# Sixteen first modulation units with places of their own, shared by two engines as they arrive

## The chip, the cores and the metric

One core of a Trainium2 chip runs the whole kernel. The metric is device time in microseconds of one execution: the median of some runs, with the lowest and highest. Times inside an execution are counted from its first instruction, as the profile counts them.

## The reference, cut to what matters

Two transformer parts follow one another over 256 tokens of width 1024. The change touches only the very beginning of the first part: the modulation of the first feed-forward layer, for the tokens (`lat`, conditioned by `c`) and for 256 context tokens (`cx`, conditioned by `c_ctx`).

```python
def _rms(t, g):
    t32 = t.astype(jnp.float32)
    y = t32 * lax.rsqrt(jnp.mean(t32 * t32, axis=-1, keepdims=True) + NORM_EPS)
    return y.astype(t.dtype) * g

def _modulate(t, g, shift, scale):
    return _rms(t, g) * (1 + scale) + shift

def _swiglu(h, w13, w2):
    gte, up = jnp.split(h @ w13, 2, axis=-1)
    return (jax.nn.silu(gte) * up) @ w2
...
        mod = (jax.nn.silu(c) @ mod_w[i] + mod_b[i]).reshape(bsz, 3, 3, 1, D_MODEL)
        modc = (jax.nn.silu(c_ctx) @ mod_w[i] + mod_b[i]).reshape(3, 3, D_MODEL)
        lat = lat + 0.5 * mod[:, 0, 2] * _swiglu(_modulate(lat, norm_g[i, 0], mod[:, 0, 0], mod[:, 0, 1]), ffn_w13[i, 0], ffn_w2[i, 0])
```

`mod_w[0]` has 9 x 1024 columns. The first 2048 of them give the first shift and the first scale; they are the sixteen units of this study, 128 columns (512 KB) each. The other units are loaded and summed during the feed-forward layers and are not touched.

## The kernel before, in words

Features lie on the 128 partitions, in eight tiles `k`; the 512 columns are 256 context tokens and 256 tokens. Each engine has a program of its own, written out by hand, and the engines meet at semaphores. TensorE's products in full precision are three passes over parts: every weight unit of 128 x 1024 arrives in one of four slots of `raw`, ScalarE copies it to `high` (rounded), VectorE or GpSimd subtracts to `low` (the rest, `low_parts`, line 1840), and `take()` on TensorE waits until `low` is ready. An input tile likewise has a high part (ScalarE, `shift`, line 1389) and a low part (VectorE, `split`, line 2079).

The start, before the change: SyncE issues the vectors, the condition row, units 0 to 7 into the eight places of `mod_raw`, the constants, context and x; then it waits, place by place, until a unit has been used, loads units 8 to 15 into the same places, and issues the first four weight units of `w13`. TensorE spreads the two condition rows over the partitions (line 901, in PSUM), ScalarE takes their Silu into `cond_rows`, and the sums over a unit are made in one of two ways: by TensorE (`mod_products`, line 913, three units of each eight, eight products of two columns each) or by VectorE (line 2039, five of each eight, for two streams each). VectorE adds the bias (lines 2050 and 2053).

For the mean square, ScalarE squares the eight tiles of x (line 1355), TensorE adds them with a matrix of ones (line 933), ScalarE copies the resulting row, and TensorE turns it into columns (line 939). ScalarE takes the root, VectorE the reciprocal (`invert`), and TensorE spreads it over 128 x 512 (`norm_scale`, line 694). `stay_busy` then issues fillers whose result nobody reads. VectorE scales (line 1817), ScalarE shifts, VectorE splits, tile after tile.

The first feed-forward layer begins with `project_first`: TensorE takes all four weight units, and in the first half of the tiles (`k` 0 to 3) multiplies each input tile with all four as soon as it is there (lines 720 and 721, its low part at 725). The second half goes unit after unit (lines 617 to 619). Everything after that is a stream of weight units, in loops.

## Time and profile before

| what | value |
| --- | --- |
| median of three runs | 3571.95 us (3570.09 to 3575.18) |
| profiled execution | 3568.15 us |
| its span, first to last instruction | 3566.4 us |
| TensorE busy | 3538.0 us, 99% |
| VectorE, ScalarE, GpSimd busy | 2577.1, 1583.6 and 1010.7 us |
| mean granted TensorE clock | 0.998 |
| HBM traffic over the span | 191 GB/s |

A busy TensorE says that products follow one another, not that they are the useful ones, and not at which clock. The profile's clock is the share of 2.4 GHz that was granted; 0.50 is 1.2 GHz. A matrix product in 32-bit floats (not the three-part one) is two passes, and each pass is a row of the profile.

### The profile page before, as it was taken

To read this page: it belongs to the slowest core of one execution; us is meant where nothing else is said; L and a number is where in the kernel's file an instruction comes from. 1 tells how busy PE (TensorE), PEld (TensorE's weight loads), DVE (VectorE), ACT (ScalarE), POOL (GpSimd) and SP (SyncE) were. 2 spreads that over 40 slices of the span, in tenths; PEclk is the share of its full clock that TensorE was granted. 3 is DMA by queue.
4 is the path that set the end of the run, shared out by engine and by line. 5 is a ranking of instruction groups with operands and counts; after the bars stand their busy time and mean duration, and the time that the engine had idled before them with its cause. 6 is when DMAs were issued, how large, how long until landed. Compare 5 with 4: busy or idle time off the path is not lost.

```text
span 3566.4 us, 65562 instructions
## 1 busy us (share of the span) xinstructions
PE 3538.0 (99%) x22726; PEld 3255.9 (91%) x22726; DVE 2577.1 (72%) x4719; ACT 1583.6 (44%) x2206; POOL 1010.7 (28%) x430
## 2 busy tenths in 40 slices
PE   9999999999999999999999999999999999999999
PEld 7888888888888889999999999888899999998887
DVE  7868787867784466665379667888753697668887
ACT  3222323223322355456555555444465655554443
POOL 0000000000000000036688777000167787770000
PEclk9999999999999999999999999999999999999999
DMA  7555444554453333664567666777755576667776
GB/s 257 190 160 173 159 145 139 171 180 155 158 169 109 100 95 121 198 217 136 152 202 239 220 220 224 258 252 255 245 163 161 156 245 218 220 226 250 253 251 214
DMA packets 203269, 682.50 MB, mean 191 GB/s; under 512 B 22497, under 2 KB 24673, under 8 KB 193889
## 3 DMA queue, kind: packets, MB, share of 16 engines
q1 hardware_dynamic: 174162, 570.31, 50.1%
q10 hardware_dynamic: 28944, 109.98, 8.9%
q8 instruction: 106, 1.74, 0.2%
q14 instruction: 57, 0.47, 0.0%
HBM read 643.50 MB, written 36.70 MB: 191 GB/s over the span
## 4 chain that ended last, share of the span: by engine, by line
PE 93%; DVE 3%; DMA 1%; ACT 1%; issue 1%; SPq 0%; DVEq 0%; ACTq 0%
PE bank L617 29%; PE bank L619 28%; PE bank L618 28%; PE bank L1258 2%; PE bank L875 1%; DVE low L1840 1%; DMA acts_in<-acts_spill 1%; PE bank L853 1%; PE bank L720 0%; PE bank L721 0%; PE bank L725 0%; PE bank L665 0%; DMA x<-in_x 0%; PE bank L865 0%; PE bank L672 0%
## 5 line engine op out<-in xcount | busy, mean ns | idle before, releaser
L578 POOL TENSOR_TENSOR low<-raw,high 128x1024 fp32r<-128x1024 f32 x426 | 1010.5, 2379 | 2206.4 <-ACT high L1342 2176.7
L1342 ACT ACTIVATE high<-raw 128x1024 fp32r<-128x1024 f32 x1040 | 1092.1, 1056 | 1212.6 <-PE bank L619 866.3
L617 PE MATMUL bank<-h_lo,high 128*128 128x256 f32 (+1 forms) x4080 | 1249.6, 306 | 5.0 <-DVE sb_v L2251 1.6
L618 PE MATMUL bank<-h_hi,high 128*128 128x256 f32 (+1 forms) x4080 | 1246.0, 305 | 0.0
L619 PE MATMUL bank<-h_hi,low 128*128 128x256 f32 (+1 forms) x4080 | 1246.0, 305 | 0.0
L617 PEld LDWEIGHTS bank<-h_lo,high 128*128 128x128 f32 x4080 | 779.7, 191 | 39.8 <-issue 4.0
L618 PEld LDWEIGHTS bank<-h_hi,high 128*128 128x128 f32 x4080 | 779.7, 191 | 32.7 <-issue 0.7
L619 PEld LDWEIGHTS bank<-h_hi,low 128*128 128x128 f32 x4080 | 779.8, 191 | 32.0
L1840 DVE TENSOR_TENSOR low<-raw,high 128x1024 fp32r<-128x1024 f32 x618 | 739.8, 1219 | 24.0 <-ACT high L1342 22.6
L617 PE MATMUL bank<-low,weighed_hi 128*128 128x512 f32 x1024 | 389.0, 380 | 1.7 <-DVE weighed_lo L1840 1.6
L618 PE MATMUL bank<-high,weighed_hi 128*128 128x512 f32 x1024 | 388.1, 379 | 0.0
L619 PE MATMUL bank<-high,weighed_lo 128*128 128x512 f32 x1024 | 388.1, 379 | 0.0
L1946 DVE CUSTOM_DVE_ANT_0 late_junk<-late_raw,cond_rows 128x1024 f32<-128x1024 f32 x256 | 313.3, 1224 | 6.6
L617 PE MATMUL bank<-up_lo,high 128*128 128x512 f32 (+1 forms) x768 | 272.9, 355 | 1.5 <-DVE up_lo L1840 1.5
L618 PE MATMUL bank<-up_hi,high 128*128 128x512 f32 (+1 forms) x768 | 272.8, 355 | 0.0
L619 PE MATMUL bank<-up_hi,low 128*128 128x512 f32 (+1 forms) x768 | 272.8, 355 | 0.0
L1685 ACT ACTIVATE acts_out<-bank 128x256 f32<-128x256 f32 x256 | 98.3, 384 | 328.7 <-PE bank L619 328.6
L617 PEld LDWEIGHTS bank<-low,weighed_hi 128*128 128x128 f32 x1024 | 193.5, 189 | 32.2 <-issue 4.9
L619 PEld LDWEIGHTS bank<-high,weighed_lo 128*128 128x128 f32 x1024 | 193.5, 189 | 27.5
L618 PEld LDWEIGHTS bank<-high,weighed_hi 128*128 128x128 f32 x1024 | 193.5, 189 | 27.1
L2535 DVE TENSOR_TENSOR weight_of<-bank,weight_of 128x512 f32 x128 | 88.5, 691 | 152.3 <-ACT weight_of L1719 151.2
L1887 DVE SCALAR_TENSOR_TENSOR x<-bank,mod,x 128x256 f32<-128x256 f32 (+1 forms) x136 | 60.7, 480 | 164.5 <-PE bank L619 163.2
(339 smaller groups left out, 4547.3 us busy)
## 6 DMA issues: line engine op xcount, KB each, us to landing
raw<-in_experts SPq DMA_DIRECT2D x512, 512.0 KB, 3.4
raw<-in_w SPq DMA_DIRECT2D x176, 512.0 KB, 4.1
late_raw<-in_mod_late ACTq DMA_DIRECT2D x64, 1024.0 KB, 4.9
acts_spill<-acts_out ACTq DMA_DIRECT2D x128, 256.0 KB, 2.3
acts_in<-acts_spill SPq DMA_DIRECT2D x128, 256.0 KB, 3.6
raw<-in_w_in SPq DMA_DIRECT2D x56, 512.0 KB, 4.2
raw<-in_w SPq DMA_DIRECT2D x64, 384.0 KB, 3.2
raw<-in_w SPq DMA_DIRECT2D x64, 320.0 KB, 3.6
```

Source lines behind the costliest of these rows:

```text
L578: pool.tensor_tensor(low[:, col], raw[:, col], high[:, col].bitcast(f32), ALU.subtract)\
L617: pe.matmul(out, a[0], b[1], start=start, stop=False, **more)
L618: pe.matmul(out, a[0], b[0], start=False, stop=False, **more)
L619: return pe.matmul(out, a[1], b[0], start=False, stop=stop, **more)
L853: mm = pe.matmul(score_bank(n)[:, 0:keys], q(h, j, qt), k(h, j), start=(j == 0), stop=(j == nk - 1))
L1258: mm = pe.matmul(out, hot_rows[:, 1 + g % 2, q, :], hot_gated[:, g % 2, q].rearrange("p a n -> p n a"), start=True, stop=True)
L1342: act.activation(high[:, slot * UNIT:(slot + 1) * UNIT], raw[:, slot * UNIT:(slot + 1) * UNIT], ACT.Copy)\
L1685: act.activation(by_halves(acts_out[:, j % 4, :]), unpaired(ps[j % 2][:, 0:TOK]), ACT.Gelu)\
L1840: return dve.tensor_tensor(lo, whole, hi.bitcast(f32), ALU.subtract)
L1887: ins = dve.scalar_tensor_tensor(out=out, in0=bank, scalar=mod[:, bass.ds(j * 2 + col, 1)], in1=old, op0=ALU.mult, op1=ALU.add)
L1946: dve.tensor_tensor_reduce(out=late_junk, in0=late_raw[:, (2 * slot + u) * UNIT:(2 * slot + u + 1) * UNIT], in1=cond_rows[:, stream, :], s ...
L2535: dve.tensor_tensor(out, sums[:, 1], out, ALU.add).then_inc(S["spread_copied"], 1)
```

## The change

The sixteen units each get a place (`mod_unit`: eight in `mod_raw`, eight in `mod_raw_late`, where the high and low parts of the first input will lie later), so that SyncE issues all loads without a wait, with the condition row first, and context and x after the fourth unit. TensorE and VectorE take eight units each, listed by arrival; VectorE reads the spread condition rows from PSUM, where ScalarE now leaves the Silu, and ScalarE copies them to `cond_rows` after the last sum. GpSimd adds the eight squares into one tile, and TensorE sums that over the partitions straight into four columns. Fillers `stay_warm` stand between TensorE's units; units 13, 14 and 15 lie around `norm_scale`, and the gains of the last three tiles are made in the middle of the first normalisation (`last_mods`). The first four weight units are made ready one by one between the tiles and taken in turns (`FIRST_TURNS`).

```diff
-MOD_TILE = [3, 0, 4, 5, 1, 6, 2, 7]
-MOD_BY_PE, MOD_BY_DVE = (1, 4, 6), (0, 2, 3, 5, 7)
+MOD_TILE = [3, 0, 4, 5, 6, 1, 7, 2, 0, 3, 1, 4, 2, 5, 6, 7]
+MOD_BY_PE, MOD_BY_DVE = (1, 5, 7, 9, 11, 13, 14, 15), (0, 2, 3, 4, 6, 8, 10, 12)
+MOD_AHEAD = 4
+MOD_BANK = [0] * 8 + [1] * 5 + [6] * 3
+FIRST_TURNS = [(0, (0, 1)), (1, (0, 1)), (0, (2, 3)), (1, (2, 3)), (2, (0, 1, 2, 3)), (3, (0, 1, 2, 3))]
...
+        mod_raw_late = arena(2 * KD * 512).take("mod_raw_late", 8 * UNIT)
+        mod_unit = [(mod_raw, mod_raw_late)[n // 8][:, n % 8 * UNIT:(n % 8 + 1) * UNIT] for n in range(EARLY)]
...
+            sp.dma_start(cond_row, io["cond_rows"]).then_inc(row_loaded, 16)
             sp.dma_start(vecs, io["vecs"]).then_inc(cond_loaded, 16)
-            sp.dma_start(cond_row, io["cond_rows"]).then_inc(cond_loaded, 16)
-            for s in range(8):
-                mod_load(s, s)
+            mod_load(0, MOD_AHEAD)
             sp.dma_start(consts[:, :], io["consts"]).then_inc(x_loaded, 16)
             sp.dma_start(x1[:, :, CTX], io["ctx"]).then_inc(x_loaded, 16)
             sp.dma_start(x1[:, :, LAT], io["x"]).then_inc(x_loaded, 16)
-            for s in range(8):
-                if s in MOD_BY_PE:
-                    sp.wait_ge(S["mod_used_pe"], by_pe.next())
-                else:
-                    sp.wait_ge(S["mod_used_dve"], by_dve.next())
-                mod_load(s, 8 + s)
-            for s in range(SLOTS):
+            mod_load(MOD_AHEAD, EARLY - 2)
+            issue(io["w13"][0])
+            mod_load(EARLY - 2, EARLY)
+            for s in range(1, SLOTS):
                 issue(io["w13"][s])
...
+            pool.memset(picked, 1.0).then_inc(S["ones_ready"], 1)
+            pool.wait_ge(S["squared"], T["squared"].next())
+            for k in range(1, KD):
+                pool.wait_ge(S["squared"], T["squared"].next())
+                if k > 1:
+                    pool.wait_ge(S["gathered"], T["gathered"].next())
+                pool.tensor_tensor(squares1[:, 0, :], squares1[:, 0, :], squares1[:, k, :], ALU.add).then_inc(S["gathered"], 1)
...
+                if staged:
+                    for n, tiles in FIRST_TURNS:
+                        if n == len(w):
+                            w.append(take())
+                        for k in tiles:
+                            if n == 0:
+                                wait("normed", per_tile)
+                            a, b = parts(n, k)
+                            pe.matmul(banks[n], a[0], b[0], start=(k == 0), stop=False)
+                            pe.matmul(banks[n], a[1], b[0], start=False, stop=False)
+                        for k in tiles:
+                            if n == 0:
+                                wait("split")
+                            a, b = parts(n, k)
+                            pe.matmul(banks[n], a[0], b[1], start=False, stop=False)
...
+            def stay_warm(n, cols=512):
+
+                for _ in range(n):
+                    pe.matmul(ps[7][:, 0:cols], picked[:, 0, 0:P], picked.rearrange("p a t -> p (a t)")[:, 0:cols],
+                              start=True, stop=True)
+
             wait("ones_ready")
-            pe.wait_ge(cond_loaded, 32)
+            stay_warm(2)
+            pe.wait_ge(row_loaded, 16)
...
-            mod_products(0)
+            mod_product(1)
+            stay_warm(4)
+            for n in (5, 7, 9):
+                mod_product(n)
+                stay_warm(1, TOK)
+            mod_product(11)
             pe.wait_ge(x_loaded, 48)
...
+            wait("gathered", KD - 1)
+            T["squared"].next(KD)
+            for c in range(4):
+                mm = pe.matmul(ps[7][:, c:c + 1], squares1[:, 0, c * P:(c + 1) * P], ones[:, 0:1], start=True, stop=True)
+            mm.then_inc(S["summed"], 1)
+            mod_product(13)
             norm_scale(both, alone=False)
-            stay_busy(FILL_FIRST, 6)
-
-            wait("mod_added", 2)
-            hidden_layer(both)
+            mod_product(14)
+            mod_product(15)
...
-                act.activation(cond_rows[:, s, :], ps_pairs[1 + s][:, :], ACT.Silu).then_inc(S["cond_ready"], 1)
+                act.activation(ps_pairs[1 + s][:, :], ps_pairs[1 + s][:, :], ACT.Silu).then_inc(S["cond_ready"], 1)
...
+            act.wait_ge(S["mod_used_dve"], JUNK + 2 * len(MOD_BY_DVE))
...
+            keep_cond(0)
+            first_high(0)
+            keep_cond(1)
...
+            for stream in range(2):
+                wait("cond_ready")
+                for n in MOD_BY_DVE[:2]:
+                    mod_sum(n, stream)
+            for n in MOD_BY_DVE[2:]:
+                for stream in range(2):
+                    mod_sum(n, stream)
...
+            invert(4)
+            wait("mod_used_pe", 2)
...
+            first_gain(0, 10)
+            dve.memset(idle[:, 12:13], 0.0).then_inc(S["vectors_ready"], 1)
+
+            def last_mods():
+
+                wait("cond_ready", 2)
+                wait("mod_used_pe", 3)
+                mod_biased(26, ps[6][:, 26:32])
+                settle()
+                first_gain(10, 16)
...
-            ffn(0, 0, both, two, (0, HALF), inverted=True, last_low=True, then=(0, 1))
+            ffn(0, 0, both, two, (0, HALF), inverted=True, then=(0, 1),
+                ahead={1: lambda: low_parts(1), 3: lambda: low_parts(1), 4: lambda: low_parts(1), 5: last_mods, 6: lambda: low_parts(1)})
```

## Rows read from the trace of the kernel before

**Rows 1.** The page's first part: busy time, share of the span and instructions.

```profile
PE 3538.0 (99%) x22726; PEld 3255.9 (91%) x22726; DVE 2577.1 (72%) x4719; ACT 1583.6 (44%) x2206; POOL 1010.7 (28%) x430
```

**Rows 2.** Timeline of TensorE to 45: start, us, engine, line, operation, count.

```profile
3.50 7.16 PE L901 MATMUL bank<-cond_row,picked 1*128 1x512 f32 x8 [3.50 <-DMA cond_row<-in_cond_rows]
10.59 10.40 PE L913 MATMUL bank<-cond,mod_raw 128*128 128x2 f32 x48
22.25 8.87 PE L933 MATMUL bank<-h,consts 128*128 128x512 f32 x16 [1.26 <-ACT h L1355]
30.96 1.84 PE L913 MATMUL bank<-cond,mod_raw 128*128 128x2 f32 x16
32.73 1.05 PE L939 MATMUL bank<-consts,late_junk 1*128 1x1 f32 x8
...
38.45 2.05 PE L694 MATMUL bank<-consts,rms 128*128 128x128 f32 x8
...
42.80 0.49 PE L720 MATMUL bank<-h_hi,high 128*128 128x512 f32 x1 [0.17 <-issue]
```

**Rows 3.** The chain of waits, one piece: start, us, what.

```profile
49.99 0.86 PE bank L725 x4
```

**Rows 4.** Timeline of ScalarE, 20 to 64; idle time before, with its releaser.

```profile
21.48 4.27 ACT L1355 ACTIVATE h<-x 128x512 f32<-128x512 f32 x8 [8.45 <-DMA x<-in_x]
...
33.24 1.06 ACT L1481 ACTIVATE high<-raw 128x1024 fp32r<-128x1024 f32 x1 [1.49 <-DMA raw<-in_w]
...
38.29 1.06 ACT L1481 ACTIVATE high<-raw 128x1024 fp32r<-128x1024 f32 x1 [0.18 <-DMA raw<-in_w]
...
41.12 0.91 ACT L1389 ACTIVATE h_hi<-h,mod 128x256 fp32r<-128x256 f32 x2 [1.77 <-DVE h L1817]
...
61.32 0.60 ACT L1414 ACTIVATE act_out<-bank 128x512 f32<-128x512 f32 x1 [1.40 <-PE bank L619]
```

**Rows 5.** Timeline of VectorE to 56, columns as before.

```profile
8.34 1.22 DVE L2039 CUSTOM_DVE_ANT_0 mod_junk<-mod_raw,cond_rows 128x1024 f32<-128x1024 f32 x1 [4.61 <-ACT cond_rows L1472]
...
12.20 1.22 DVE L2039 CUSTOM_DVE_ANT_0 mod_junk<-mod_raw,cond_rows 128x1024 f32<-128x1024 f32 x1 [0.34 <-DMA mod_raw<-in_mod_w]
...
22.85 1.22 DVE L2039 CUSTOM_DVE_ANT_0 mod_junk<-mod_raw,cond_rows 128x1024 f32<-128x1024 f32 x1 [0.90 <-DMA mod_raw<-in_mod_w]
...
33.34 1.22 DVE L2039 CUSTOM_DVE_ANT_0 mod_junk<-mod_raw,cond_rows 128x1024 f32<-128x1024 f32 x1
...
40.54 0.87 DVE L1817 SCALAR_TENSOR_TENSOR h<-x,gain,bank 128x256 f32<-128x256 f32 x2 [0.69 <-PE bank L694]
41.33 1.22 DVE L1840 TENSOR_TENSOR low<-raw,high 128x1024 fp32r<-128x1024 f32 x1
42.47 0.86 DVE L1817 SCALAR_TENSOR_TENSOR h<-x,gain,bank 128x256 f32<-128x256 f32 x2
...
44.83 0.87 DVE L2079 SCALAR_TENSOR_TENSOR h_lo<-h,mod,h_hi 128x256 fp32r<-128x256 f32 x2
```

**Rows 6.** Stretches: length, TensorE's busy time, granted clock, DMA share, GB/s.

```profile
34.00:36.00 2.00, 2.00 (x20) 1.00 1.03 394
36.00:38.00 2.00, 2.00 (x11) 0.51 0.83 256
42.00:43.00 1.00, 0.83 (x4) 0.56 0.97 406
1312.00:1314.00 2.00, 2.00 (x13) 0.66 0.49 195
```

**Rows 7.** GpSimd's subtractions: ns min/median/max, first and last start.

```profile
L578 POOL TENSOR_TENSOR low<-raw,high x426: 2348/2379/2421, 1568.6 to 3215.0; 128x1024 fp32r<-128x1024 f32 x142
```

**Rows 8.** Timeline of TensorE at the second normalisation.

```profile
388.42 1.16 PE L694 MATMUL bank<-consts,rms 128*128 128x128 f32 x8
```

**Rows 9.** Timeline of TensorE, head sums of the attention.

```profile
1308.58 3.63 PE L982 MATMUL bank<-consts,qk_squares 128*128 128x1 f32 x32
```

More of the change, by code:

```diff
@@ L69 @@
 FILL_TILE = {512: (8, 6), 256: (4, 6)}
-FILL_FIRST = 5
 HIDDEN = -1e30
@@ L703, in norm, with project_first @@
                 norm_scale(cols)
-            def project_first(outs, rhs, per_tile=1):
-                w = [take() for _ in outs]
+            def project_first(outs, rhs, per_tile=1, staged=False):
+                w = [] if staged else [take() for _ in outs]
                 def parts(n, k):
@@ L905, in _, with mod_product @@
             both = slice(0, 512)
[L907 to L917 removed]
+            def mod_product(n):
+                pe.wait_ge(mod_full[n], 16)
+                bank, col = ps[MOD_BANK[n]], n // 8 * 2 * KD + 2 * MOD_TILE[n]
+                for k in range(KD):
+                    mm = pe.matmul(bank[:, col:col + 2], mod_unit[n][:, k * P:(k + 1) * P], cond_v[:, k, :],
+                                   start=(k == 0), stop=(k == KD - 1))
+                mm.then_inc(S["mod_used_pe"], 1)
             def hidden_layer(cols):
@@ L1502, in _ @@
             late_load(0, 0)
-            hidden_layer(0, 0, both, two, (0, HALF))
+            hidden_layer(0, 0, both, two, (0, HALF), behind=first_high)
             roots(both)
@@ L1813, in norm @@
                 for k in range(KD):
-                    if last_low and k == 1:
-                        low_parts(1)
+                    if ahead and k in ahead:
+                        ahead[k]()
                     for c, g in gains(k):
@@ L2056, in _, with mod_sum @@
-            dve.wait_ge(S["mod_added"], 2 + EARLY // 8)
+            def mod_sum(n, stream):
+                half, u = n // 8, sum(m // 8 == n // 8 for m in MOD_BY_DVE if m < n)
+                junk = T["mod_used_dve"].n % JUNK
+                dve.wait_ge(mod_full[n], 16)
+                dve.wait_ge(S["mod_used_dve"], T["mod_used_dve"].next())
+                dve.tensor_tensor_reduce(out=mod_junk[:, junk * UNIT:(junk + 1) * UNIT], in0=mod_unit[n],
+                                         in1=ps_pairs[1 + stream][:, :], scale=1.0, scalar=0.0, op0=ALU.mult, op1=ALU.add,
+                                         accum_out=mod_sums[:, half, 2 * u + stream:2 * u + stream + 1])\
+                    .then_inc(S["mod_used_dve"], 1)
@@ new lines, in mod_biased, with first_gain @@
+            def mod_biased(first, sums):
+                c = slice(first, first + sums.shape[-1])
+                mark(dve.tensor_tensor(mod[:, c], sums, vecs[:, c.start + V_MODB:c.stop + V_MODB], ALU.add))
+            def first_gain(first, last):
+                mark(dve.scalar_tensor_tensor(out=gain[:, first:last], in0=mod[:, 2 * KD + first:2 * KD + last], scalar=1.0,
+                                              in1=vecs[:, V_NORMG + first:V_NORMG + last], op0=ALU.add, op1=ALU.mult))
+                settle()
@@ L2081, in split @@
                     ins.then_inc(S["split"], 1)
-                if not first.get("kept_low"):
+                if not first.get("kept_low") and not first.get("ahead"):
                     make_gain(layer, sub)
```

106 lines of the change are left out of this document (35 added, 71 removed).

## The prediction

> **What bounds the kernel now.** I read the page's busy times first. TensorE is busy 3538.0 of 3566.4 us [rows 1], so only the time before it first runs without a gap can be won, unless its work shrinks, and the diff leaves that work alone. The timeline of TensorE [rows 2] shows where the gapless part begins: the first product of the first feed-forward starts at 42.80. The four tiles of `project_first` are 96 products of 0.215 us (four in 0.86 [rows 3]), 20.7 us; ScalarE sees the third end at about 61.2 [rows 4], so the fourth, 12 products on, ends at 63.8. From there both kernels do the same. The question is only when that fourth tile ends afterwards: **63.8 before**.
>
> Read backwards from 42.80 [rows 2]: eight passes of `norm_scale` from 38.45 (2.05 us) and ten fillers; before them two modulation units on TensorE, the transposed sum, one unit, and eight ones-products over the squares from 22.25 (8.87 us), which waited for x at 21.48 [rows 4]. VectorE meanwhile takes 20 sums of 1.22 us from 8.34 to 34.56 [rows 5].
>
> The granted clock [rows 6] is 1.00 (2.4 GHz) at 34 to 36, 0.51 (1.2 GHz) at 36 to 38 and 0.56 at 42 to 43. It fell 5 us after the wide products had ended at 31.0, while TensorE was fully busy with products of two columns, and rose some 4.4 us after 38.45. The half level shows in paces too: 48 passes of three units take 10.40 us (3.5 a unit), 16 passes 1.84 (1.8 a unit) at full level [rows 2]. The 16 passes from 22.25 (8.87 us) are about 4.6 at 0.86 and the rest at 0.43, so that rise came 4.0 us after their start.
>
> **Transfers.** The queue is never idle, and the bytes ahead of each transfer decide. Unit 5 lands at 12.20, unit 8 at 22.85 [rows 5], the first weight unit at 33.24 and the fourth at 38.29 [rows 4]; eight 512 KB transfers from 22.85 to 33.24 are 1.30 each. From unit 5 to x at 21.48 are 9.3 us, less 2.6 for units 6 and 7: constants, context and x take 6.7. In the new order unit 3 lands at 12.20 - 2.6 = 9.6, x at 16.3 and unit n (4 to 13) at 16.3 + 1.3(n - 3): unit 5 at 18.9, 11 at 26.7, 12 at 28.0, 13 at 29.3. The first weight unit follows at 30.6, units 14 and 15 at 31.9 and 33.2, and the other weights where they were, up to 38.3. Dropping the queue's waits thus brings x forward by 5 us and the last modulation units not at all. `late_load` now goes out near 33.6 in place of 38.3; its 1 MB costs at most two such transfers, 2.6 us, on the last weights, which have that slack below.
>
> **VectorE.** It now has 16 sums. The spread rows reach it from TensorE: the two `stay_warm` products (four passes at 0.86) start when GpSimd's memset is done. No row has a 512-column memset; it lies between its 0 and the 2.4 us of a two-input pass over 1024 columns [rows 7], and I take 0.8, so 1.6 to 5.1, and then the eight spread passes (7.2 us [rows 2]) to 12.1. The second stream's rows are ready 1.2 us later, units 0, 2 and 3 are done by 18.0, and from unit 4 (17.6) on each pair of sums (2.4) fits the 2.6 between two of its units. So unit 12 decides: 28.0 + 2.4 = 30.4, reciprocal 30.6, biases and gain by 31.3. In1 from PSUM I cost at nothing: the scaling, with in1 there, and the split, with all in SBUF, both take 0.87 a pair [rows 5]; were each sum 0.1 longer, the last two would add 0.2.
>
> **GpSimd.** ScalarE's eight squares (4.27 us [rows 4]) run from 16.4, so the seven adds can begin at 17.5. A 128x1024 subtraction takes GpSimd 2.38 us [rows 7]; half the columns is 1.2, with 0.15 for its own semaphore: done at 26.9. Bounds: 1.2 and 2.5 each, 25.9 to 35.0. The Trainium skill, GPSIMD Engine Reference, § 4.1 Engine selection, speaks against this move: two-input elementwise work is about twice as slow there as on VectorE. The trace agrees (2.38 against VectorE's 1.22 for the same subtraction). By that rule TensorE, which did this sum before, should keep it; by the rows it needs the result only at 29.4, so the slower engine has 2.4 us of cover.
>
> **TensorE.** Spread to 12.1, unit 1 at half level to 15.6, four wide `stay_warm` products: 4.0 us until the clock rises, then 3.4 passes, 21.1. Now it is behind the transfers: unit 5, a filler of two short passes (0.43), 7, filler, 9, filler, 11 take 4 x 1.75 + 1.3, to 29.4; the four column sums 1.0 (as the eight narrow passes from 32.73 [rows 2]), unit 13 to 32.1, `norm_scale` 1.0 (1.16 at full level with the last one's end [rows 8], against 2.05) to 33.1. VectorE's first scaled tile starts at **T0 = 33.2**; before it was 40.54 [rows 5].
>
> **From T0 on.** Before, the four tiles ended 23.3 after T0. Now VectorE has more in this chain: three more low parts lie in it (1.14 each, 41.33 to 42.47), and `last_mods` (some 0.6). With 0.79 for each pair of scalings (40.54 to 41.33) or splits [rows 5] in the new order, split(1) ends at T0 + 5.1, low part 1 at 6.2, split(3) at 10.5, low part 3 at 13.8, split(7) at 17.8. ScalarE's three moved high parts (1.06) and its shifts (0.91 a tile [rows 4]) stay ahead. TensorE, in turns, can do 16 products before split(3) and from there 80 without a gap (17.2): end at T0 + 27.8. Before, all weights were waited for but ready. The turns are thus no saving here: 7.3 won at T0, 4.5 given back.
>
> Units 14 and 15 lie behind `norm_scale` in TensorE's order, with the first tile queued behind them. At full level they end at T0 + 3.5 and cost nothing: the end is 61.0, 2.8 gained. The last wide filler ends at 27.6, and after it come only columns of one and two until 32.1. Elsewhere too the clock fell after such a stretch: 32 one-column passes from 1308.58 (3.63 us [rows 9]), clock 0.66 from 1312 to 1314 [rows 6]. If it falls around `norm_scale`, the two units take 7.0, the tiles start at T0 + 6.9 at half level, 4.0 us give 9 products, and the other 87 take 18.7: T0 + 29.6, that is 62.8, 1.0 gained. I take 62.3, **1.5 us gained**, nearer to the second.
>
> **Rivals.** *The clock falls while the units still arrive* (the other side). The fillers are short. If the clock is down by 25, unit 9 takes 3.5 and its filler 0.9: 29.8; unit 11 33.3, sums 34.7, unit 13 38.2, `norm_scale` 40.2; T0 = 40.3 and, with 14 and 15 at half level, the end 69.9: 6.1 lost. If it rose already at 5.1, spread and `stay_warm` would be over at 13.8 and TensorE would wait 5.1 us for unit 5; down from there, the same count gives T0 = 42.6 and 72.2: 8.4 lost. It decides if the clock is lost before unit 11. Against it: the fillers break up the narrow work every 2.2 us, and no fall in the trace has wide work that near. The Trainium skill, TensorE: Matmul & The Clock Gate, Part 1, calls the half level the default that activity releases; the paces at 3.50 and 10.59 agree.
>
> *GpSimd is late.* It decides from 2.4 us on. At the upper bound (35.0) TensorE's sum ends at 36, unit 13 at 37.8, T0 is 38.9 and the end 66.7 to 68.5: 2.9 to 4.7 lost. For: nothing in the trace lets GpSimd compute before 1568. Against: its 426 subtractions lie within 2348 to 2421 ns [rows 7]. The Trainium skill, GPSIMD Engine Reference, § 2.1 Instruction dispatch, has the first call to a freshly loaded kernel pay about 6 us; by that estimate the adds end at 32.9 and the end is near 64.6 to 66.4. No row here shows it.
>
> *It does what it says in full.* The clock rises early and holds, TensorE waits for data alone: unit 13 at 31.0, T0 = 32.1, end 59.9, 3.9 gained. No row lets T0 come before unit 12 and its sums, 31.8. So a gain of more than 4.3 has no room.
>
> **How the numbers follow.** The profiled execution took 3568.15 us (span 3566.4), 3.8 below the median 3571.95, within the runs' 3570.09 to 3575.18. The sum gives 3568.15 - 1.5 = 3566.65; carried to the median, **3570.4**. Chances: forecast (1.0 to 2.8 gained) 0.55, gain in full 0.15, clock lost 0.20, GpSimd late 0.10. On the median the cases give 3569.1 to 3571, 3568.1, 3578 to 3580.3 and 3574.9 to 3576.7; with the runs' own 2 us the range is **3566.5 to 3577.5**, which leaves out most of the clock's case. Two tenths of a per cent, about what a measurement of this kernel can tell from no change, is 7.1 us; the gain can't reach it but by the runs' scatter, and the loss only in the second form of the clock's case: faster 0.07, same 0.82, slower 0.11.
>
> **What would show it.** In the profile of the changed kernel: x at about 16.3 and the sixteenth sum at 30.4; the seventh GpSimd add near 27; granted clock 1.00 from about 20 to 32; the first scaled tile at 33.2; TensorE gapless from about 44 and the fourth tile's end at 62.3. The forecast is wrong if the clock reads 0.5 between 22 and 30, if the adds end after 29.4, or if the stretch behind the fourth tile is no longer the same.

## The result, and the profile after

The changed kernel takes 3575.47 us (median of 22 runs, 3572.94 to 3578.51), the kernel before 3570.59 (22 runs, 3567.15 to 3575.18): a ratio of 1.0014, 95% interval 1.0008 to 1.0020. The prediction was 3570.4, a small gain; it is a small loss of about 5 us, inside the stated range but on the other side of the kernel before. The profiled execution took 3574.61 us, its span is 3572.8.

The page's first part after, answering to [rows 1]:

```profile
PE 3546.5 (99%) x22750; PEld 3263.7 (91%) x22750; DVE 2573.2 (72%) x4710; ACT 1585.3 (44%) x2207; POOL 1021.0 (29%) x438
```

TensorE's share is still 99%, though it is busy 8.5 us longer: the share doesn't show that products run slower, only their paces do. Timeline of TensorE after, to 46 (columns as in [rows 2]):

```profile
5.03 7.19 PE L929 MATMUL bank<-cond_row,picked 1*128 1x512 f32 x8
12.15 3.57 PE L940 MATMUL bank<-cond,mod_raw 128*128 128x2 f32 x16
15.59 6.14 PE L920 MATMUL bank<-picked 128*128 128x512 f32 x8
21.57 1.84 PE L940 MATMUL bank<-cond,mod_raw 128*128 128x2 f32 x16
23.27 0.68 PE L920 MATMUL bank<-picked 128*128 128x256 f32 x2
...
26.00 2.15 PE L940 MATMUL bank<-cond,mod_raw_late 128*128 128x2 f32 x16
28.01 1.20 PE L920 MATMUL bank<-picked 128*128 128x256 f32 x2
29.01 3.41 PE L940 MATMUL bank<-cond,mod_raw_late 128*128 128x2 f32 x16
32.28 1.85 PE L963 MATMUL bank<-consts,h 128*128 128x1 f32 x8
33.99 3.55 PE L940 MATMUL bank<-cond,mod_raw_late 128*128 128x2 f32 x16
37.40 2.06 PE L700 MATMUL bank<-consts,rms 128*128 128x128 f32 x8
39.25 6.83 PE L940 MATMUL bank<-cond,mod_raw_late 128*128 128x2 f32 x32
45.93 0.77 PE L729 MATMUL bank<-h_hi,high 128*128 128x512 f32 x1
```

Unit 5 (21.57) takes 1.84 us, unit 11 (29.01) 3.41; the same filler takes 0.68 and then 1.20. Nothing is idle in between. The stretches after, answering to [rows 6] (length; busy time of TensorE, its weight loads, VectorE, ScalarE and GpSimd, with counts; granted clock, DMA share, GB/s):

```profile
26.00:28.00 2.00, 2.00 (x17) 2.00 (x16) 1.90 (x5) 0.00 (x0) 1.71 (x3) 0.85 1.03 410
28.00:30.00 2.00, 2.00 (x9) 1.82 (x9) 2.00 (x5) 0.00 (x0) 0.98 (x1) 0.50 1.04 410
...
50.00:52.00 2.00, 2.00 (x8) 1.65 (x7) 1.93 (x8) 0.91 (x2) 0.00 (x0) 0.68 0.57 231
52.00:54.00 2.00, 2.00 (x11) 1.76 (x10) 2.00 (x5) 0.40 (x1) 0.00 (x0) 1.00 0.00 0
```

A mean of 0.85 over 26 to 28 puts the fall from 2.4 to 1.2 GHz at 27.4 (1.4 us at 1.00, 0.6 at 0.50), one of 0.68 over 50 to 52 the rise at 51.3, 5.4 us behind the first wide product. TensorE was busy for 2.00 of 2.00 us when the clock fell. (Ahead of the first change of level in a trace this view prints 1.00 even where the paces are those of the half level, as 3.57 for unit 1; there the paces count.)

ScalarE after (the squares of x, and its end of the third tile), VectorE (last sum, gain, first scaled tile, last split), GpSimd (the seven adds), each from its timeline:

```profile
17.91 4.27 ACT L1380 ACTIVATE h<-x 128x512 f32<-128x512 f32 x8 [3.34 <-DMA x<-in_x]
...
67.06 0.60 ACT L1441 ACTIVATE act_out<-bank 128x512 f32<-128x512 f32 x1 [1.40 <-PE bank L625]
```

```profile
30.94 1.21 DVE L2067 CUSTOM_DVE_ANT_0 mod_junk<-mod_raw_late,bank 128x1024 f32<-128x1024 f32 x1
...
34.81 0.17 DVE L2079 SCALAR_TENSOR_TENSOR gain<-mod,vecs 128x10 f32<-128x10 f32 x1
...
39.49 0.87 DVE L1851 SCALAR_TENSOR_TENSOR h<-x,gain,bank 128x256 f32<-128x256 f32 x2 [4.39 <-PE bank L700]
...
55.45 1.67 DVE L2133 SCALAR_TENSOR_TENSOR h_lo<-h,mod,h_hi 128x256 fp32r<-128x256 f32 x4
```

```profile
19.21 9.78 POOL L590 TENSOR_TENSOR h<-h 128x512 f32<-128x512 f32 x7 [17.94 <-ACT h L1380]
```

The third tile ends for ScalarE at 67.06, before at 61.32 [rows 4]: 5.7 us of the 6.4 by which the span grew, so the loss is made ahead of it. What follows the third tile takes 3505.1 us before and 3505.7 after; over all profiles of this study it lies between 3501.9 and 3510.6, about as wide as the scatter of the runs themselves. So kernels are compared below by two rows of their profiles, the first scaled tile (**T0**) and the third tile's end (**E3**), beside the ratio. The profile before has T0 = 40.54 and E3 = 61.32; after, 39.49 and 67.06.

T0 and E3 come from one execution each, and executions of the same instructions differ. TensorE's program up to T0 is the same in the changed kernel and in two of the runs below (low parts on GpSimd; units 14, 15 short), yet T0 is 39.49, 39.45 and 42.05: in the last the clock rose and fell earlier. A run whose spread of the condition took 3.8 to 4.3 us in place of 7.2 began in this early way and has a star in the table. Differences of 2 or 3 us count only between runs that began alike.

### The profile page after: what moved, and what is told of

Read it like the earlier page. It is cut to its first block, busy times and chain, and to the rows that moved or that the text cites. A ratio compares the mean times of both kernels' runs of the same rounds, so it can differ in the third digit from the quotient of the medians.

```text
span 3572.8 us, 65611 instructions
## 1 busy us (share of the span) xinstructions
PE 3546.5 (99%) x22750; PEld 3263.7 (91%) x22750; DVE 2573.2 (72%) x4710; ACT 1585.3 (44%) x2207; POOL 1021.0 (29%) x438
## 4 chain that ended last, share of the span: by engine, by line
PE 95%; DVE 2%; ACT 1%; DMA 0%; issue 0%; SPq 0%; DVEq 0%; POOL 0%; ACTq 0%; POOLq 0%
PE bank L623 29%; PE bank L625 29%; PE bank L624 29%; PE bank L1283 2%; PE bank L896 1%; PE bank L874 1%; PE bank L940 1%; DMA acts_in<-acts_spill 0%; DVE low L1874 0%; PE bank L671 0%; PE bank L741 0%; PE bank L746 0%; PE bank L742 0%; PE bank L920 0%; PE bank L886 0%
## 5 line engine op out<-in xcount | busy, mean ns | idle before, releaser
L625 PEld LDWEIGHTS bank<-high,weighed_lo 128*128 128x128 f32 x1024 | 193.5, 189 | 27.4
```

What stands on the lines that cost most here:

```text
L625: return pe.matmul(out, a[1], b[0], start=False, stop=stop, **more)
```

## Experiments

Theory C: TensorE's clock falls while the narrow units are worked on, and the half level sets T0 and the start of the tiles. Rivals are named at each run. All edits are to the changed kernel but for the last control; each ratio is to the kernel before as it ran beside that run (its medians there are 3569.8 to 3571.3), so kernels are compared by ratios rather than by medians. The runs with adds of 8 columns, with wide units, with 512 columns and with short units leave out part of the sums; the others compute all.

| kernel | T0 | E3 | median | ratio (95%) |
| --- | --- | --- | --- | --- |
| changed | 39.49 | 67.06 | 3575.47 | 1.0014 (1.0008 to 1.0020) |
| adds of 8 columns * | 42.13 | 68.89 | 3576.98 | 1.0014 (1.0005 to 1.0023) |
| wide fillers | 41.99 | 68.50 | 3577.91 | 1.0015 (1.0006 to 1.0024) |
| wide fillers to the end | 40.50 | 70.42 | 3580.28 | 1.0026 (1.0015 to 1.0037) |
| no fillers * | 40.10 | 66.56 | 3573.60 | 1.0006 (0.9996 to 1.0015) |
| units wide | 33.64 | 59.12 | 3566.55 | 0.9990 (0.9981 to 0.9999) |
| units 5 to 11 wide * | 34.70 | 62.34 | 3567.93 | 0.9992 (0.9983 to 1.0002) |
| condition as weights, 512 columns * | 35.62 | 61.09 | 3566.58 | 0.9987 (0.9978 to 0.9997) |
| units 14, 15 short * | 42.05 | 67.52 | 3573.48 | 1.0007 (0.9997 to 1.0016) |
| low parts on GpSimd | 39.45 | 67.04 | 3576.73 | 1.0016 (1.0006 to 1.0025) |
| three units less, rows in SBUF | 45.57 | 74.84 | 3580.87 | 1.0027 (1.0017 to 1.0037) |
| rows in SBUF alone * | 41.36 | 68.88 | 3576.13 | 1.0019 (1.0009 to 1.0028) |
| three units less, rows in PSUM | 40.33 | 67.23 | 3573.88 | 1.0014 (1.0005 to 1.0023) |
| condition as weights, in full | 36.20 | 62.02 | 3569.19 | 0.9997 (0.9988 to 1.0006) |
| the same, turned early | 33.22 | 59.37 | 3567.37 | 0.9994 (0.9985 to 1.0003) |
| kernel before, units wide | 39.18 | 59.92 | 3568.51 | 0.9994 (0.9985 to 1.0003) |

**Is it GpSimd?** The adds shrink to 8 columns.

```diff
-                pool.tensor_tensor(squares1[:, 0, :], squares1[:, 0, :], squares1[:, k, :], ALU.add).then_inc(S["gathered"], 1)
+                pool.tensor_tensor(squares1[:, 0, 0:8], squares1[:, 0, 0:8], squares1[:, k, 0:8], ALU.add).then_inc(S["gathered"], 1)
```

> GpSimd adds 8 columns in place of 512 in each of its seven adds, so the sum of squares is left out for the rest. Theory C: the column sums on TensorE start where unit 11 ends, 32.3, as before; nothing moves by more than 0.5 us. Theory G: the sums come up to 5 us earlier and the time falls by 3 us or more.

The adds were over at 22 us, and still the column sums began only at 34.91, behind unit 11:

```profile
31.64 3.41 PE L940 MATMUL bank<-cond,mod_raw_late 128*128 128x2 f32 x16
34.91 1.84 PE L963 MATMUL bank<-consts,h 128*128 128x1 f32 x8
```

GpSimd doesn't set T0. That T0 moved by more than the expected 0.5 us has another cause: in this execution the clock rose already during the spread (4.14 us for eight passes, not 7.19) and fell at 21.6, the second form of the clock's rival, T0 = 42.13 against its 42.6. The run with units 14 and 15 short has its adds whole, began the same way and has T0 = 42.05.

**Can fillers hold the clock?** Fillers of 512 columns in place of 256; the same with one behind unit 11 and more behind `norm_scale` and unit 14; none at all.

```diff
-                stay_warm(1, TOK)
+                stay_warm(1)
...
+            stay_warm(1)
...
+            stay_busy(3, 6)
```

```diff
-                stay_warm(1, TOK)
```

> The changed kernel with its three fillers between units 5, 7, 9 and 11 twice as wide (512 columns). Theory C (the clock, lost at 27.4, is what costs): the clock holds some units longer, to about 32 to 34; unit 11 ends near 31, unit 13 near 33.7, the first scaled tile starts near 35 in place of 39.5, units 14 and 15 still run at half level, and the fourth tile ends near 64 to 65 in place of 69.6: 4 to 5 us faster than the changed kernel, about level with the kernel before. Theory G (GpSimd's adds set the first scaled tile): the tile stays at 39 to 40, since the adds end at 29.0 as before, and the time is that of the changed kernel or 1 us more for the wider fillers. Theory D (VectorE's chain with the low parts in it sets the end): T0 comes earlier as in C, but the end follows it at no less than 27.8 us.

> As the run with wide fillers, one more of them behind unit 11, and three 128-column fillers each behind norm_scale and behind unit 14. Theory C: the granted clock reads 1.00 from 20 until the first products; first scaled tile near 35.7, unit 15 ends near 40, the first products run at full level, and the fourth tile ends near 63.5 (T0 + 27.8): 6 us faster than the changed kernel and within 1 us of the kernel before. Theory G: first scaled tile stays at 39 to 40, end 67 or later. Theory D agrees with C here in the end, and adds that TensorE now waits for VectorE between the first products.

> The changed kernel without its three fillers between units 5, 7, 9 and 11. Theory C with fillers too short to matter: the clock falls a little earlier, near 24 to 27, the 1.9 us of the fillers are saved, so the first scaled tile lies between 38.5 and 40.5 and the time within 1.5 us of the changed kernel. If the short fillers do hold the clock for some time, the fall comes some 3 us earlier, the tile near 41 and the time 1 to 2 us more. Theory G: no difference at all, tile at 39.5.

They can't. Each fall is worked out, as above, from the mean clock of the stretch of 2 us in which it lies. With wide fillers the clock held until 27.8, with wide fillers to the end until 30.6. Up to there the two runs issue the same instructions, so these 2.8 us are a difference between executions and not the work of the additional filler. In the second TensorE's timeline reads

```profile
28.43 1.10 PE L920 MATMUL bank<-picked 128*128 128x512 f32 x2
29.38 2.34 PE L940 MATMUL bank<-cond,mod_raw_late 128*128 128x2 f32 x16
31.58 2.06 PE L920 MATMUL bank<-picked 128*128 128x512 f32 x2
```

and each filler costs 0.95 us at full and 1.8 at half level on the way to T0, which came at 41.99 and 40.50 in place of the 35 and 35.7 expected. Without fillers the clock fell at 22.4, yet T0 is only 0.6 later than in the changed kernel, and 2.0 earlier than in the run with adds of 8 columns, which began in the same early way. The ratio is 1.0006 in place of 1.0014, with intervals that overlap: the fillers cost about what the longer full level gives. Fillers of 512 columns every 2.6 us don't hold the clock.

**Does a held clock give the forecast back?** Each unit on TensorE becomes two products of 512 columns; then units 5 to 11 alone, 1 and 13 to 15 narrow again; then all, with the two columns of the condition as the weights (and its four warm products in four different banks). The second and third diffs are to the first.

```diff
-                for k in range(KD):
-                    mm = pe.matmul(bank[:, col:col + 2], mod_unit[n][:, k * P:(k + 1) * P], cond_v[:, k, :],
-                                   start=(k == 0), stop=(k == KD - 1))
+                for k in range(2):
+                    mm = pe.matmul(bank, mod_unit[n][:, k * P:(k + 1) * P], mod_unit[n][:, k * 512:(k + 1) * 512],
+                                   start=True, stop=True)
```

> Each of TensorE's eight modulation units becomes two products of 512 columns (the unit with itself) in place of eight products of two columns: as long at the full level, but wide. This leaves TensorE's half of the modulation sums out. Theory C (the clock falls because narrow products of these units do not keep it up, and each unit then takes 3.5 us instead of 1.8): granted clock 1.00 from about 20 us on, no fall before the feed-forward, first scaled tile at 33 to 35 us instead of 39.49, ScalarE's end of the third tile at 58.5 to 61 instead of 67.06: 6 to 8 us shorter than the changed kernel, 2 to 3 shorter than the kernel before. Rival W (the path is set by the waits on arriving units, the column sums and the rest of the chain, whatever the clock): first scaled tile stays within 1 us of 39.5 and the third tile at 66 to 67.

```diff
-                for k in range(2):
+                for k in range(2 if 1 < n < 13 else KD):
+                    if 1 < n < 13:
...
```

> Units 5, 7, 9 and 11 as two products of 512 columns (their sums are left out), units 1, 13, 14 and 15 narrow as in the change. This makes the state that the prediction assumed: a clock that holds until TensorE has unit 11. Prediction's step: column sums at about 30, first scaled tile at 33 to 34; then the clock falls around norm_scale and units 14 and 15 with the first products run at half level: third tile at 59.5 to 61.5. Rival (the three late units alone suffice to lose the time): the clock falls before norm_scale, unit 13 takes 3.5 us, first scaled tile at 36 or later and third tile at 63 or later.

```diff
-                    mm = pe.matmul(bank, mod_unit[n][:, k * P:(k + 1) * P], mod_unit[n][:, k * 512:(k + 1) * 512],
+                    mm = pe.matmul(bank[0:2, :], cond_v[:, k, :], mod_unit[n][:, k * 512:(k + 1) * 512],
```

> TensorE's eight units as two products of 512 columns, as in the run with wide units, but with the two columns of the condition as the weights and the unit as the moving operand (2 of 128 output rows); this leaves TensorE's half of the modulation sums out. If the clock is held by products that are long, whatever they multiply, it stays at 1.00, the first scaled tile comes at 33 to 35 us and the third tile at 59 to 60.5, and a modulation that is computed so would be worth building. If it is not, the clock falls at 22 to 28 and the first scaled tile comes at 39 to 42.

It does. With all units wide the paces are those of the full level from the end of the warm products on, and the clock reads 1.00; T0 is 33.64 (forecast 33.2), E3 59.12. Of its TensorE timeline, the third filler, unit 11 and `norm_scale`:

```profile
27.38 0.59 PE L920 MATMUL bank<-picked 128*128 128x256 f32 x2
28.12 1.98 PE L940 MATMUL bank<-mod_raw_late 128*128 128x512 f32 x4
32.55 1.05 PE L700 MATMUL bank<-consts,rms 128*128 128x128 f32 x8
```

A unit takes about as long as at full level before (1.8 us), so TensorE's work is not less; the clock is what differs. The second run is the state that the prediction assumed, a clock that falls around `norm_scale`; its TensorE timeline:

```profile
28.36 1.98 PE L941 MATMUL bank<-mod_raw_late 128*128 128x512 f32 x4 [0.15 <-DMA mod_raw_late<-in_mod_w]
...
30.99 1.93 PE L944 MATMUL bank<-cond,mod_raw_late 128*128 128x2 f32 x16
32.78 1.88 PE L700 MATMUL bank<-consts,rms 128*128 128x128 f32 x8
34.45 6.83 PE L944 MATMUL bank<-cond,mod_raw_late 128*128 128x2 f32 x32
```

Unit 13 is still at full level, 14 and 15 (6.83) are not; E3 is T0 + 27.6. Both of its times still miss what was expected (T0 33 to 34, E3 59.5 to 61.5): unit 11 starts at 28.36, behind its transfer, and `norm_scale` already runs in part at half level (1.88; the mean clock over 32 to 34 is 0.75). The third shows that the clock also comes back and holds with weights of two columns, here with 512 columns moving: it had fallen while TensorE waited for unit 5, rose at 25.2 and stayed. With unit 5 at half level, T0 and E3 came 0.6 us behind the ranges expected.

**What sets the end behind T0?** One product of eight for units 14 and 15; and the four low parts on GpSimd.

```diff
-                for k in range(KD):
+                tiles = 1 if n > 13 else KD
+                for k in range(tiles):
...
-                                   start=(k == 0), stop=(k == KD - 1))
+                                   start=(k == 0), stop=(k == tiles - 1))
```

> Units 14 and 15, which lie on TensorE between norm_scale and the first tile, make one product of eight each; this leaves seven eighths of their sums out. Theory C: they cost 6.83 us at the half level in the changed kernel, during which VectorE's tiles are already coming; without them the first product starts at about T0 + 1.5 instead of T0 + 6.4, the clock rises some 4 us after it, and the third tile ends 2 to 3 us earlier than 67.06. Rival D (VectorE's chain of scaled tiles and low parts alone sets the end from T0 on): third tile unchanged within 0.5 us.

```diff
+            for slot in range(SLOTS):
+                low_part(slot)
...
-                ahead={1: lambda: low_parts(1), 3: lambda: low_parts(1), 4: lambda: low_parts(1), 5: last_mods, 6: lambda: low_parts(1)})
+                ahead={5: last_mods})
```

> The first four low parts, which the change put between VectorE's scaled tiles (four times 1.14 us), are made by GpSimd instead. Rival D (VectorE's chain sets the end): the split's last part ends about 4.5 us earlier than 57.1 and the third tile likewise, at about 62.5. Theory C (the half-level start of TensorE sets it): the split ends 4 us earlier but the third tile only 0.5 to 1.5 us earlier, at 65.5 to 66.5.

Both engines are close. With the units short, E3 is T0 + 25.47 in place of T0 + 27.57, 2.1 less, and 7.8 behind the end of VectorE's last split; with all units wide it is also T0 + 25.48 and 7.8. So VectorE's chain alone gives T0 + 25.5, and the two units at half level add 2.1. (T0 itself is 42.05 because the clock rose early and fell at 21.2, so E3 didn't come ahead of 67.06 as expected. Nor did the clock rise some 4 us behind the first product: that was at 44.15, the rise at 52.0, and TensorE waited for VectorE in between.) The low parts on GpSimd moved nothing, E3 67.04, and both expectations failed: VectorE's chain didn't get shorter. Its split of one tile takes longer while GpSimd subtracts (VectorE's timeline, then GpSimd's):

```profile
46.28 4.29 DVE L2135 SCALAR_TENSOR_TENSOR h_lo<-h,mod,h_hi 128x256 fp32r<-128x256 f32 x2
```

```profile
42.76 7.53 POOL L576 TENSOR_TENSOR low<-raw,high 128x1024 fp32r<-128x1024 f32 x3 [4.09 <-ACT high L1515]
```

4.29 us in place of 0.87.

**Less narrow work on TensorE.** Units 13 to 15 to VectorE, no fillers between the units, five products of 128 columns (ten passes) behind `norm_scale`, low parts on GpSimd, the Silu in SBUF as before; then the Silu in SBUF alone; then the three units on VectorE without the other two parts.

```diff
-MOD_BY_PE, MOD_BY_DVE = (1, 5, 7, 9, 11, 13, 14, 15), (0, 2, 3, 4, 6, 8, 10, 12)
+MOD_BY_PE, MOD_BY_DVE = (1, 5, 7, 9, 11), (0, 2, 3, 4, 6, 8, 10, 12, 13, 14, 15)
...
-                act.activation(ps_pairs[1 + s][:, :], ps_pairs[1 + s][:, :], ACT.Silu).then_inc(S["cond_ready"], 1)
+                act.activation(cond_rows[:, s, :], ps_pairs[1 + s][:, :], ACT.Silu).then_inc(S["cond_ready"], 1)
```

> A version drawn from the theory: units 13, 14 and 15 go to VectorE, so that TensorE has five narrow units instead of eight and none between norm_scale and the first tile; no fillers between the units; six wide passes behind norm_scale to bring the clock up; the first four low parts on GpSimd; the spread rows' Silu goes into SBUF as in the kernel before. Theory C: first scaled tile at 37 to 38 us, third tile at 59.5 to 61.5: 5 to 7 us shorter than the changed kernel and 0 to 2 shorter than the kernel before. If VectorE, now with 22 sums, is the bound instead, the sum of unit 13 holds up the gain and the first scaled tile comes at 39 or later: no gain over the kernel before.

> One part of the change undone: the spread rows' Silu writes SBUF, as in the kernel before, and VectorE's sums read both operands from SBUF; all else as changed. Theory S (VectorE and GpSimd slow each other when both read two operands from SBUF, as in the run with three more units on VectorE, where the sums took 2.28 us and the adds 15.66 us in all): from the first add on, the sums take 2.3 us instead of 1.22 and the seven adds end at 34 to 35 us instead of 28.99, so that the column sums start at about 35 instead of 32.28, the first scaled tile comes at 41.5 to 43 and ScalarE's third tile at 69 to 71: 2 to 4 us slower than the changed kernel. Rival (the place of the operand costs nothing, as the prediction had it): all within 0.5 us of the changed kernel.

```diff
-                                         in1=ps_pairs[1 + stream][:, :], scale=1.0, scalar=0.0, op0=ALU.mult, op1=ALU.add,
+                                         in1=ps_pairs[1 + stream][:, :] if n < 13 else cond_rows[:, stream, :], scale=1.0, scalar=0.0, op0=ALU.mult, op1=ALU.add,
```

> A version drawn from the runs so far: units 13, 14 and 15 go to VectorE, the first two behind the gain and the third between its scaled tiles; they read a copy of the rows in SBUF, made by ScalarE before x lands, while the earlier sums read PSUM as in the change; no fillers between TensorE's units; ten narrow-time wide passes behind norm_scale; the low parts stay on VectorE. Theory C (the narrow units at half level are what delays the start): column sums by 34.7, first scaled tile at 37.5 to 38.5 instead of 39.49, TensorE's first product at about 40 to 41 instead of 45.93. From there VectorE's chain sets the end: split ends 19.6 us after the first scaled tile, at 57 to 58, and ScalarE's third tile comes at 64 to 66 instead of 67.06: 1 to 3 us faster than the changed kernel, still 2 or more behind the kernel before (61.32). Rival: the end is TensorE's own work behind its first product; then the third tile comes 4 to 5 us earlier, at 62 to 63.

The first has the latest third tile of all. Four more sums lie ahead of its first scaled tile on VectorE, and its sums and GpSimd's instructions slow each other, which the second run shows by itself (VectorE's timeline, then GpSimd's, rows in SBUF alone):

```profile
18.34 1.22 DVE L2061 CUSTOM_DVE_ANT_0 mod_junk<-mod_raw,cond_rows 128x1024 f32<-128x1024 f32 x1 [3.17 <-DMA mod_raw<-in_mod_w]
...
19.49 2.29 DVE L2061 CUSTOM_DVE_ANT_0 mod_junk<-mod_raw,cond_rows 128x1024 f32<-128x1024 f32 x1
```

```profile
18.35 15.66 POOL L590 TENSOR_TENSOR h<-h 128x512 f32<-128x512 f32 x7 [17.09 <-ACT h L1380]
```

With both operands in SBUF a sum takes 2.29 us while GpSimd adds, and the adds 15.66 us in place of 9.78; with one operand in PSUM 1.22 and 9.78. The Trainium skill, SBUF — State Buffer, "SBUF: two separate sides", says that a VectorE operation with two SBUF inputs and a GpSimd operation that reads SBUF exclude each other for a whole instruction; these rows agree. T0 and E3 of that run, 41.36 and 68.88, come near the 41.5 and 69 expected, but not for the expected reason: they lie within a microsecond of the run with adds of 8 columns, whose clock also fell early. The adds were over at 34.01 and unit 11 at 34.20, so here the contention is just hidden behind TensorE. In the third run I had overlooked that the four sums of units 13 and 14 (35.74 to 40.33) lie ahead of the first scaled tile on VectorE: T0 is 40.33, not 37.5 to 38.5, and E3, 67.23, is that of the changed kernel.

**A version that computes all and holds the clock.** Each unit as two rows: the condition's two columns as the weights, 128 columns of the unit moving. ScalarE copies the rows to SBUF in three pieces, and products with a 2 by 2 identity turn them into columns. Then the turns and `norm_scale` go ahead of unit 13 (the last part of the diff, which is to the first of the two).

```diff
-                    mm = pe.matmul(bank[:, col:col + 2], mod_unit[n][:, k * P:(k + 1) * P], cond_v[:, k, :],
+                    mm = pe.matmul(bank[0:2, col:col + P], cond_v[:, k, :], mod_unit[n][:, k * P:(k + 1) * P],
                                    start=(k == 0), stop=(k == KD - 1))
...
+            def turn_units(bank, first, last, kept):
+                wait("row_kept", kept)
+                for u in range(first, last):
+                    mm = pe.matmul(bank[:, 2 * (u - first):2 * (u - first) + 2], mod_rows[:, u * P:(u + 1) * P], ident[0:2, 0:2],
+                                   start=True, stop=True)
...
-            mod_product(13)
+            turn_units(ps[0], 0, 5, 2)
             norm_scale(both, alone=False)
+            mod_product(13)
```

> TensorE's eight units are computed in full, but with the two columns of the condition as the weights and 128 columns of the unit as the moving operand, so that a unit gives two rows of 128 in eight products; ScalarE copies the rows to SBUF in three pieces, and eight small products with a 2 by 2 identity turn them into columns, five behind unit 13 and three behind the first turn of the first tile. Theory C: the clock holds or comes back, as with units of 512 columns; column sums at 30 to 32 us, first scaled tile at 34 to 36.5 (0.5 to 1 later than with wide units, for the copies and turns), ScalarE's third tile at 59.5 to 62: 5 to 7 us faster than the changed kernel, 0 to 3 faster than the kernel before. If 128 columns with 2 weight columns do not hold the clock, units take 3.5 us, the first scaled tile comes at 40 or later and the third tile at 67 or later.

> As the run with the condition as the weights, which computes all, but the turn of the first five units and norm_scale come ahead of unit 13, the copy of the last three units' rows comes one tile later on ScalarE, and their turn behind the second turn of the first tiles. VectorE waits for unit 13 before its first low half. In the run before it TensorE waited 1.20 us for unit 13's transfer with the turns and norm_scale queued behind it. Theory: turns at 30.8 to 32.0, gain at 32.4, first scaled tile at 33.3 to 33.8 instead of 36.20, ScalarE's third tile at 59 to 60 instead of 62.02: some 2 us shorter than the kernel before (61.32) and 7 shorter than the changed kernel. If VectorE's chain from the first scaled tile is held by units 13 to 15, which now end near 39, the third tile comes at 61 or later.

TensorE's timeline of the second:

```profile
20.21 1.91 PE L942 MATMUL bank<-mod_raw,cond 128*2 128x128 f32 x16 [0.27 <-DMA mod_raw<-in_mod_w]
...
27.89 1.91 PE L942 MATMUL bank<-mod_raw_late,cond 128*2 128x128 f32 x16
29.73 1.05 PE L973 MATMUL bank<-consts,h 128*128 128x1 f32 x8
30.71 1.27 PE L950 MATMUL bank<-consts,late_junk 2*128 2x2 f32 x10
32.02 1.16 PE L700 MATMUL bank<-consts,rms 128*128 128x128 f32 x8
33.11 5.40 PE L942 MATMUL bank<-mod_raw_late,cond 128*2 128x128 f32 x48
```

From unit 5 on all units take 1.9 us or less, `norm_scale` 1.16, and up to there TensorE waits only for transfers. In the first of the two it waited 1.20 us for unit 13 with the turns and `norm_scale` behind; in the second T0 is 33.22 and E3 59.37, 7.7 us ahead of the changed kernel and 1.95 ahead of the kernel before. That T0 is the forecast's 33.2 is chance, since the turns lie ahead of it and unit 13 no longer does. By the medians (3567.37 and 3569.83) the lead over the kernel before is 2.5 us, ratio 0.9994 (0.9985 to 1.0003): its sign isn't certain from the times alone. The lead over the changed kernel is: the ratios 0.9994 and 1.0014 have intervals that don't meet and are some 7 us apart.

**How much of that is the change's?** The control: the kernel before with its six units wide, so that their sums are left out.

```diff
-                    for k in range(KD):
-                        mm = pe.matmul(ps[half][:, 2 * u:2 * u + 2], mod_raw[:, s * UNIT + k * P:s * UNIT + (k + 1) * P],
-                                       cond_v[:, k, :], start=(k == 0), stop=(k == KD - 1))
+                    for k in range(2):
+                        mm = pe.matmul(ps[half], mod_raw[:, s * UNIT + k * P:s * UNIT + (k + 1) * P],
+                                       mod_raw[:, s * UNIT + k * 512:s * UNIT + (k + 1) * 512], start=True, stop=True)
```

> The kernel before, with the eight narrow products of each of TensorE's six units replaced by two products of 512 columns of the unit with itself; this leaves TensorE's part of the modulation sums out. Theory C: its last two units take 3.5 us instead of 4.88 and norm_scale 1.0 instead of 2.05, so that the first scaled tile comes at 38 to 38.5 us instead of 40.54 and the third tile at 59 to 60 instead of 61.32. The change in its wide form (third tile at 59.12) would then have little or nothing of its own. If the kernel before is held by VectorE's sums and the weights instead, it stays within 0.7 us of 61.32, and the gain of the wide form is the change's own.

Its E3 is 59.92, 1.4 ahead of the kernel before, with T0 at 39.18. It doesn't hold the clock all the way. TensorE waits for x from 18.4 to 22.5, and the next stretches (columns as above) read 0.59 and 0.56:

```profile
22.00:24.00 2.00, 1.46 (x2) 0.83 (x3) 1.07 (x3) 2.00 (x5) 0.00 (x0) 0.59 1.03 410
24.00:26.00 2.00, 2.00 (x4) 0.73 (x3) 1.91 (x5) 2.00 (x4) 0.00 (x0) 0.56 1.03 410
```

But its T0 hangs on VectorE, whose sums run to 34.99 and whose low parts to 38.78; `norm_scale` was over at 38.46. With TensorE's half level thus off the path in both, the two kernels differ by 0.55 us (59.92 to 59.37; the changed kernel with all units wide, which like the control leaves sums out, has 59.12), which one execution each can't tell from nothing: what the change wins ahead of T0 (6.0) it gives back behind it (T0 + 26.2 in place of T0 + 20.7). A kernel before that computes all, with its units turned round, was not run.

## Why the prediction was wrong, point by point

- **The step that failed** is TensorE's: units 5 to 11 at full level to 29.4, sums, unit 13 and `norm_scale` to 33.1, that is, the assumption that the fillers between the units hold the clock until `norm_scale`. It fell at 27.4, with the third filler still to come; from there units and fillers took about twice as long (3.41 in place of 1.84, 1.20 in place of 0.68), and T0 came at 39.49. With the clock held it is 33.64 (units wide) or 33.22 (turned early). So the rival "the clock falls while the units still arrive" took place (its first form said T0 = 40.3 and a loss of 6.1; it was 39.49 and 5.7; an end at 69.9, it was 69.5, 12 products behind E3), though it had the clock down by 25. I had given it 0.20, with the argument that "no fall in the trace has wide work that near"; that no row showed it was no evidence, since none of the rows I read mixed the two kinds of product.
- **The range.** That 3575.47 lies inside it is luck. The range left out most of the clock's case, which was put at 3578 to 3580.3, and the kernel before came out at 3570.59, 1.4 us below the 3571.95 that the forecast started from.
- **The 6.3 us** between 33.2 and 39.49, by rows: unit 5 starts 0.5 later, as the warm products take longer; units 5 to 11 with their fillers take 10.7 in place of 8.3 (2.4); sums 0.7; unit 13 1.7; `norm_scale` with VectorE's start 1.0.
- **The transfers** are a second term of wrong size: x comes at 17.91, not 16.3, and the units 1.6 us later too (VectorE starts on unit 4 at 19.19, as it lands, not 17.6). The slower TensorE hides this in the changed kernel. In the run with units 5 to 11 wide, the state that the prediction assumed, it shows: T0 = 34.70 and E3 = 62.34, 1.0 behind the kernel before, where the forecast for that state was 1.0 ahead. Its ratio, 0.9992 (0.9983 to 1.0002), neither shows nor excludes the 1.5 us that were forecast.
- **Behind T0** the step held, in part because two misses nearly cancel (the first product at T0 + 6.4, not 6.9; the clock's rise 5.4 us behind it, not 4.0): the last split ends at T0 + 17.6 (forecast 17.8), and with units 14 and 15 at half level the tiles end at T0 + 30.0 (E3 plus 12 products; forecast 29.6). That VectorE's longer chain costs 4.5 agrees with the 4.7 measured (from T0 to E3 25.5 in the runs with units wide, with 512 columns or with units 14 and 15 short, 20.8 before).
- **GpSimd** ended at 28.99 in place of 26.9: 1.40 an add, not 1.35 (no row stood behind its 0.15 for the semaphore), and x 1.6 later, the transfers' term again. It was hidden in any case: the sums began behind unit 11, at 32.28. A first call of some 6 us, which the Trainium skill, GPSIMD Engine Reference, § 2.1 Instruction dispatch, gives for a freshly loaded kernel and which I had weighed, doesn't show here: the first add starts 1.3 us after the first square.
- **In1 from PSUM at no cost** was right (1.22 a sum), and more than that: SBUF would have cost a microsecond a sum beside the adds.
- **The mean clock.** The 22 runs of the changed kernel have mean clocks of 0.993 to 0.996, those at 0.993 a mean of 3577.7 us, those at 0.996 of 3574.0 (four each; the profiled run has 0.996). This fits the profiles, in which the clock at the start rises and falls at different times; that it explains the runs' differences isn't shown.

## What to carry to other kernels

A TensorE that is busy without a gap may still run at half level: beside the busy share, read the paces of a shape in two places, and cost a stretch of narrow products at the lower level unless a row of the same mixture shows the higher. A small matrix-vector product can be turned round, with the vector as the weights and the matrix moving, and turned back by a tiny product; here that took the plan from a loss of 5 us to about the time of the kernel before, or 2 us under it. And before a plan is built on an earlier start, sum what it puts behind that start: here of 6.0 us won ahead of T0 5.4 were given back behind it.

## What the hardware showed that was not expected

- Products of 128 x 2 that left TensorE no gap, with wide products of 512 columns (1.1 us) every 2.6 us, ended at 1.2 GHz after 6 us in one execution (21.75 to 27.8) and 9 in another (21.44 to 30.6). The same units as 128 columns moving against two weight columns, with fillers of 256 columns, stayed at 2.4 GHz from 20 us on, with waits for transfers of up to 1.2 us among them. Which property of the narrow products lets the clock fall isn't shown.
- The rise at the start varies: the spread, eight passes with one row of weights, took 7.19 us in nine profiles and 3.8 to 4.3 in six others, with the same instructions up to there.
- VectorE and GpSimd, each with two operands in SBUF, go on one instruction for one: 2.29 and 2.24 us an instruction in place of 1.22 and 1.40; a split of 0.87 us took up to 4.29.
